# Attention over key blocks: scores issued two blocks ahead of the values, with three buffers of probabilities

### What does this kernel compute?

```python
s_s = (einsum('btgrd,bgtnld->bgrtnl', qblk, k_g) * scale - slopes * d_s)
s_s = where(ok_s, s_s, NEG_INF)
p_s = softmax(s_s.reshape(B, N_KV, GQA_GROUP, Q_BLOCK, n_top * SEL_BLOCK))
o_s = einsum('bgrtnl,bgtnld->btgrd', p_s, v_g)
...
p_w = softmax(where(ok_w, einsum('btgrd,bkgd->bgrtk', qblk, k_w) * scale - slopes * d_w, NEG_INF))
o_w = einsum('bgrtk,bkgd->btgrd', p_w, v_w)
return gblk[..., 0:1] * o_c + gblk[..., 1:2] * o_s + gblk[..., 2:3] * o_w
```

### Which lines change?

Two units of scores are issued ahead of the first values. From then on TensorE's order is scores of unit n+2, values of unit n, and it crosses the border of a query tile in the same way. `PT` has three buffers, used in turn; `SC` still has two. Scores of unit n+2 wait until the exponential of unit n is done, as they did; the exponential of unit n now waits for the values of unit n-3, and no longer for those of n-2.

```diff
-    PT = [sb("PT%d" % j, [128, 1024], BF16, st) for j in range(2)]
+    PT = [sb("PT%d" % j, [128, 1024], BF16, st) for j in range(3)]
...
-            mm = e.matmul(OB[g], lhsT=lv, rhs=PT[n % 2][:, g * 512:(g + 1) * 512], start=(idx == 0), stop=(idx == nb - 1))
+            mm = e.matmul(OB[g], lhsT=lv, rhs=PT[n % 3][:, g * 512:(g + 1) * 512], start=(idx == 0), stop=(idx == nb - 1))
...
         pe_scores(e, 0, 0)
+        pe_scores(e, 0, 1)
         for k in range(NOWN):
             for u in range(NU[k]):
-                if u + 1 < NU[k]:
-                    pe_scores(e, k, u + 1)
+
+                if u + 2 < NU[k]:
+                    pe_scores(e, k, u + 2)
                 elif k + 1 < NOWN:
-                    pe_scores(e, k + 1, 0)
+                    pe_scores(e, k + 1, u + 2 - NU[k])
                 pe_values(e, k, u)
                 for s in EX[k][u]:
                     pe_step(e, s)
...
-                if n >= 2:
-                    e.wait_ge(p_o, n - 1)
-                e.activation(out=PT[n % 2][:], in_=SC[n % 2][:], func=AF.Exp).then_inc(a_e, 1)
+                if n >= 3:
+                    e.wait_ge(p_o, n - 2)
+                e.activation(out=PT[n % 3][:], in_=SC[n % 2][:], func=AF.Exp).then_inc(a_e, 1)
```

### Where does the old version spend its time?

How to read it: one execution, slowest core, us unless ns; L and a number is a source line. 1 busy time by engine, 2 the same in 40 slices (tenths; PEclk the granted TensorE clock), 3 DMA queues, 4 the chain that set the end, 5 groups by cost and what they waited for, 6 DMA issues and landing times. The chain is left out here.

```text
span 3668.3 us, 48739 instructions; the slowest of 8 cores (3632.9 to 3668.3 us)
## 1 busy us (share of the span) xinstructions
PE 2735.8 (75%) x14693; PEld 1188.5 (32%) x14932; DVE 1322.9 (36%) x2783; ACT 1881.9 (51%) x2607; POOL 186.8 (5%) x197
## 2 busy tenths in 40 slices
PE   5687777776565535788888888878888874699999
PEld 1344444443222222233333333333333332333333
DVE  1455555552121112221212123212233444566665
ACT  0566666651121104777777877877777753311111
POOL 0000000000000020000000000000000000121110
PEclk8888888997777756999999999999999997899999
DMA  5644444433212242101011011010000013412112
GB/s 156 156 117 110 108 112 111 112 86 104 78 44 78 75 99 50 34 1 34 1 33 32 1 32 30 1 30 28 28 26 27 25 45 85 134 46 58 39 32 92
DMA packets 149888, 228.21 MB, mean 62 GB/s; under 512 B 71332, under 2 KB 96676, under 8 KB 149318
## 3 DMA queue, kind: packets, MB, share of 16 engines
q1 hardware_dynamic: 136168, 202.70, 19.8%
q0 software_dynamic: 13472, 22.38, 3.1%
HBM read 202.80 MB, written 34.89 MB: 65 GB/s over the span
## 5 line engine op out<-in xcount | busy, mean ns | idle before, releaser
L1458 ACT ACTIVATE PT<-bk 128x1024 bf16<-128x1024 f32 x1168 | 1154.3, 1023 | 417.8 <-PE bk L1336 382.2
L1355 PE MATMUL bk<-PT,Vsel 128*128 128x512 bf16 x2137 | 642.4, 380 | 230.3 <-ACT PT L1458 224.2
L1336 PE MATMUL bk<-MQ,KT 128*128 128x512 bf16 x2117 | 640.7, 381 | 7.3 <-DVE MQ L1541 4.0
L1355 PEld LDWEIGHTS bk<-PT,Vsel 128*128 128x128 bf16 x2176 | 154.2, 97 | 652.7 <-issue 610.1
L1500 DVE TENSOR_SCALAR rsc<-bk 128x1 f32<-128x1 f32 x128 | 20.0, 156 | 871.0 <-PE bk L1385 870.5
L1336 PEld LDWEIGHTS bk<-MQ,KT 128*128 128x128 bf16 x2176 | 204.6, 97 | 225.3 <-issue 10.7
L1732 ACT ACTIVATE rst<-bk 128x512 f32<-128x512 f32 x128 | 76.2, 597 | 380.2 <-PE bk L1685 343.1
L1698 PE MATMUL bk<-W2b,hid 128*128 128x512 bf16 x1003 | 239.9, 377 | 23.3 <-DVE x L1786 14.7
L1685 PE MATMUL bk<-hT,W1b 128*128 128x512 bf16 x1002 | 223.3, 379 | 17.0 <-DVE hT L1758 8.4
L477 PE MATMUL bk<-Wkv,xT 128*128 128x512 bf16 (+1 forms) x984 | 214.1, 365 | 3.2 <-issue 1.3
L1786 DVE TENSOR_TENSOR x<-bk,x 128x512 f32<-128x512 f32 x256 | 176.1, 691 | 81.2 <-PE bk L1698 73.6
(11 more groups left out here) (198 smaller groups left out, 3118.1 us busy)
## 6 DMA issues: line engine op xcount, KB each, us to landing
xs<-xr SPq DMA_DIRECT2D x128, 512.0 KB, 4.5
wst_a<-w_ada SPq DMA_DIRECT2D x8, 2048.0 KB, 9.0
w2st<-w_ff SPq DMA_DIRECT2D x32, 512.0 KB, 4.0
wst<-w_ada SPq DMA_DIRECT2D x4, 2048.0 KB, 17.7
xt_scr<-xT SPq DMA_DIRECT2D x32, 256.0 KB, 5.4
fxT<-xt_scr SPq DMA_DIRECT2D x16, 512.0 KB, 10.3
xo<-xr SPq DMA_DIRECT2D x16, 512.0 KB, 3.4
out<-xo SPq DMA_DIRECT2D x16, 512.0 KB, 2.6
```

The source lines that it names most:

```text
L1336: mm = e.matmul(o, lhsT=lk, rhs=MQ[p][g][:, s_ // 16, :], start=True, stop=(mk is None))
L1355: mm = e.matmul(OB[g], lhsT=lv, rhs=PT[n % 2][:, g * 512:(g + 1) * 512], start=(idx == 0), stop=(idx == nb - 1))
L1458: e.activation(out=PT[n % 2][:], in_=SC[n % 2][:], func=AF.Exp).then_inc(a_e, 1)
```

### What were the times without the change?

| what | us |
|---|---|
| time, median of 3 (range) | 3658.64 (3652.76 to 3660.95) |
| profiled execution: its own time | 3669.44 |
| span of its slowest core, and of all cores | 3668.3 (3632.9 to 3668.3) |
| PE busy / ACT busy / DVE busy | 2735.8 / 1881.9 / 1322.9 |
| exponentials of the units (L1458), 1168 of them | 1154.3 |
| matmuls of scores (L1336, KT) / of values (L1355, Vsel) | 640.7 / 642.4 |

### What was expected?

The prediction took a chain between exponentials, not a full engine, to bound the attention stage. Plain blocks save 245 us, less 10 us for the other steps: 235 us, giving 3424 us, range 3350 to 3495 us.

### Faster or slower?

Change in run time: -3.6%.

The changed kernel takes 3528.47 us (median of 4 runs) against 3659.8 us before (4 runs); the ratio is 0.964, with a 95% interval of 0.9618 to 0.9661. That is 131 us less, where 235 us was forecast. The time lies above the range. One of the four runs took 3637.61 us, with the cores of one die at a lower clock, and the ratio leaves it out.

What follows compares the result with a forecast made beforehand.

Steps and rivals of the forecast that it cites:

- the chain between exponentials: Attention stage: exponential, values, next scores, next exponential run in sequence; taking values out leaves 1.91 us for two blocks, was 2.34.
- The plain block: Plain loop of the attention stage: a block falls from 1.17 to 0.96 us, and 1168 of them by 245 us.
- the other 280 us of the stage: Attention stage: compressed chunks, heads, projections and copies of sums stay; less TensorE slack to hide them costs 10 us of gain.
- a gain of about 165 us: Attention stage, low case: the gain if little of the other steps is hidden any more, instead of 235 us.
- scores queued ahead: Attention stage: a score pair queued ahead covers some waits that end on DVE; no separate size given.
- The way to the other side: Attention stage: denser stream draws the clock from 1.00 to 0.75; stage 1680 us, kernel 3695 us; slower at 0.04.

### Why the forecast had the right sign and mechanism, and too large a gain

The forecast was 3424 us, 235 us less than before, with a range of 3350 to 3495 us. Measured were 3528.47 us, 131 us less.

**The main cause of the measured gain** is that the values left the chain between exponentials. In the kernel before, the exponential of a block could start only when TensorE had done the values and then the scores behind them; two blocks took 2.34 us, 0.40 us of it a wait of ScalarE. After the change exponentials in a plain run follow each other every 0.95 us instead of 1.17 us, and the values, which had waited 224.2 us for exponentials, no longer wait for them. It takes both parts of the edit. With the third buffer alone the kernel took 3661.44 us, no change. With the new order alone and two buffers it took 3646.21 us, 13 us less, and ScalarE waited 336.1 us for values where it had waited 382.2 us for scores. With both it took 3528.47 us, 131 us less.

**The plain block was forecast well.** The forecast added one exponential (1.02 us), the start of TensorE (0.14 us), a pair of scores (0.59 us) and the start of ScalarE (0.16 us): 1.91 us for two blocks, 0.96 us for one. Measured: 0.95 us.

**The step that failed** is the next one: that the other 280 us of the stage (compressed chunks, heads, projections, copies) stay, at a cost of about 10 us. That term was what remained of the stage after 1168 blocks at 1.17 us. Taken the same way after the change it is 1517.0 − 1168 × 0.95 = 407 us, 127 us more. The forecast had named this direction, a gain of about 165 us if little of these steps stays hidden, but with 80 us lost and not 127 us. A faster loop does not leave the steps between its blocks as they were: some had been hidden in the very waits that the change removes, one is asked for too early, and some are paced by another engine.

**More than half of that is one thing, the compressed chunks** (the blocks of the attention's third branch, whose scores and exponentials for the next query tile are strewn between the key blocks). The blocks among which they stand cost 73 us of the 127. TensorE makes a chunk behind the values of a key block, and ScalarE takes the chunk's exponential right behind that of the following key block, a place in its order that was chosen for the old depth. After the change it comes there before TensorE has made the chunk, behind a pair of scores and a pair of values, and stands for 0.70 and 1.21 us at two chunks of the trace, while at the second of them the scores of the next block lie ready. Its wait ahead of the chunks rose from 24.2 to 71.7 us in sum, and the interval up to a chunk's exponential from 1.255 to 1.870 us, 81 times, where a plain block had become 0.22 us shorter: 81 × (1.870 − 1.255 + 0.22) = 68 us. The run that put chunk exponentials one block later in ScalarE's order, with TensorE's order untouched, took 3469.07 us, which lies inside the forecast's range: 59 us came back, the wait ahead of the chunks fell to 10.4 us, and the interval to 1.057 us.

The Trainium skill, page "TensorE: Matmul & The Clock Gate", section "Architectural detail: the array is 16× 32×32, not 1× 128×128", says that ScalarE's queue is a strict FIFO. The trace agrees: the scores of a key block were done at 1702.18 us, but their exponential started at 1704.50 us, behind the chunk's at 1703.58 us, which stood ahead of it in the order.

**The rest, some 54 us, lies at the ends of the query tiles**; this was read from the traces and not tried by itself. The first eight blocks of a tile, where TensorE also transposes and projects the result of the last tile, took 222.1 us in sum before and 225.3 us after the change, though the 112 blocks should have become 0.22 us shorter each: 28 us are missing there. In the last nine blocks 20 us are missing, and in the two shortest tiles 6 us. In the first eight blocks TensorE stood 49 us both before and after; its waits for exponentials went from 25.5 to 0.4 us, but its waits for VectorE from 23.6 to 48.4 us. The forecast had hoped that scores queued ahead would cover waits for VectorE; there they grew. Heads and masks are not part of it: the 596 blocks among which they stand went from 745.7 to 615.4 us, the full 0.22 us each.

**The way to the other side did not come.** It was a lower clock under a denser stream of matmuls. The granted clock in the middle of the stage is 0.99, where it was 1.00 before: the upper of its two levels for nearly the whole stretch, with TensorE busy 180.24 of 200 us.

### What carries over to other kernels?

When a software pipeline gets deeper, look for every place in the order of the consuming engine that was set for the old depth: work that used to be ready when its turn came may now be asked for too early, and an engine that works in order makes everything behind it wait. In a forecast, do not carry the cost of the steps between blocks over as a constant; ask of each how much idle time is left to hide it, and whether a third engine sets its pace, as VectorE does at the ends of the tiles here. A deeper issue order and the buffer that it needs are one change: here either alone gave between nothing and a tenth of the gain.

### What did the runs show of the hardware?

Two exponentials of 1.02 us each start 0.92 us apart when nothing holds the second (1.94 us for two), so ScalarE overlaps about 0.10 us of neighbours. The Trainium skill, page "ScalarE: Activation LUTs", section "What ACT_TABLE_LOAD costs", gives an overlap of about 93 ns for back-to-back activations; the trace agrees.

A plain run of the changed kernel goes at 0.95 us a block, not at 0.92 us. In the run that starts at 1704.50 us the exponentials start at 1706.41, 1707.33, 1708.32 and 1709.24 us, by turns 0.92 and 0.99 us apart, which is 1.91 us for two. The chain from one exponential through a pair of scores to the exponential after next was forecast to take just that, and one pass of it is seen there: an exponential ends at 1707.43 us, the scores that wait for it run from 1707.57 to 1708.17 us, and their exponential starts at 1708.32 us. So this chain through the two score buffers, and not ScalarE's own rate, seems to set the plain pace now; a third score buffer was not tried.
